# Six modulation blocks per layer moved from the projections to the end of the solve and the state chain

**Profiler page.** How to read it: one execution, slowest core, us unless ns; L and a number is a source line. 1 busy time by engine, 2 the same in 40 slices (tenths; PEclk the granted TensorE clock), 3 DMA queues, 4 the chain that set the end, 5 groups by cost and what they waited for, 6 DMA issues and landing times.

```text
span 1092.9 us, 23311 instructions
## 1 busy us (share of the span) xinstructions
PE 1071.7 (98%) x9652; PEld 985.7 (90%) x9652; DVE 845.5 (77%) x1245; ACT 582.8 (53%) x894; POOL 125.8 (12%) x142
## 2 busy tenths in 40 slices
PE   8999999999999999999999999999999999999997
PEld 7889988787789999999989999888878999999997
DVE  4798998685577898987758899968756878888763
ACT  2266567622464666663455575782327566666533
POOL 0100000056002000001120000002540200000001
PEclk8999999999999999999999999999999999999999
DMA  9946555443246566667955546451614465555651
GB/s 366 355 178 227 169 180 225 171 155 137 85 166 270 179 237 224 240 235 272 328 168 193 193 160 222 164 202 58 230 59 193 154 258 178 184 189 193 230 195 39
DMA packets 41748, 214.81 MB, mean 197 GB/s; under 512 B 8096, under 2 KB 8736, under 8 KB 22336
## 3 DMA queue, kind: packets, MB, share of 16 engines
q1 hardware_dynamic: 30144, 171.65, 43.1%
q0 software_dynamic: 11520, 41.95, 10.9%
HBM read 212.01 MB, written 1.05 MB: 195 GB/s over the span
## 4 chain that ended last, share of the span: by engine, by line
PE 91%; DVE 4%; DMA 3%; issue 1%; ACT 1%; SPq 0%; DVEq 0%; ACTq 0%
PE ps L1794 18%; PE ps L1792 18%; PE ps L1793 18%; PE ps L1982 6%; PE ps L1986 6%; PE ps L1980 5%; PE ps L1812 5%; PE ps L2091 2%; PE ps L1751 2%; DMA mring<-wmod_dram 2%; DMA R<-wmod_dram 1%; DVE macc L1119 1%; PE ps L2263 1%; PE ps L2082 1%; PE ps L2007 1%
## 5 line engine op out<-in xcount | busy, mean ns | idle before, releaser
L972 ACT ACTIVATE WH<-ring 128x1024 fp32r<-128x1024 f32 x144 | 151.9, 1060 | 165.2 <-PE ps L1794 157.2
L1641 DVE TENSOR_TENSOR WLO<-ring,WH 128x1024 fp32r<-128x1024 f32 x144 | 175.4, 1231 | 68.7 <-ACT WH L972 68.7
L1794 PE MATMUL ps<-HH,WLO 128*128 128x256 f32 x736 | 208.1, 283 | 0.0
L1793 PE MATMUL ps<-HL,WH 128*128 128x256 f32 x736 | 206.7, 281 | 0.0
L1792 PE MATMUL ps<-HH,WH 128*128 128x256 f32 x736 | 205.0, 279 | 0.0
L1794 PEld LDWEIGHTS ps<-HH,WLO 128*128 128x128 f32 x736 | 138.7, 188 | 0.0
L1792 PEld LDWEIGHTS ps<-HH,WH 128*128 128x128 f32 x736 | 138.5, 188 | 0.0
L1793 PEld LDWEIGHTS ps<-HL,WH 128*128 128x128 f32 x736 | 138.0, 188 | 0.0
L567 POOL DMA_DIRECT2D mring<-wmod_dram x80 | 43.4, 542 | 764.1 <-DVE macc L1119 459.5
L1119 DVE SCALAR_TENSOR_TENSOR macc<-mring,sm,macc 128x1024 f32<-128x1024 f32 x70 | 96.4, 1378 | 19.8 <-DMA mring<-wmod_dram 17.6
L1794 PE MATMUL ps<-GH,WLO 128*128 128x256 f32 x384 | 108.3, 282 | 0.0
(11 more groups left out here) (404 smaller groups left out, 2543.4 us busy)
## 6 DMA issues: line engine op xcount, KB each, us to landing
ring<-wmain_dram SPq DMA_DIRECT2D x150, 1024.0 KB, 4.9
mring<-wmod_dram POOLq DMA_DIRECT2D x80, 512.0 KB, 5.2
G<-wmod_dram SPq DMA_DIRECT2D x3, 1024.0 KB, 9.4
R<-wmod_dram SPq DMA_DIRECT2D x2, 1024.0 KB, 16.9
TK<-wmod_dram SPq DMA_DIRECT2D x2, 1024.0 KB, 19.9
X<-x_t_dram SPq DMA_DIRECT2D x1, 1024.0 KB, 5.2
R<-wmod_dram SPq DMA_DIRECT2D x2, 512.0 KB, 12.2
y_dram<-H SPq DMA_DIRECT2D x4, 256.0 KB, 2.1
```

Of the source, the lines that this page charges most:

```text
L972: A(WH[:, n % 2, part], ring[:, b, part], ACT.Copy).then_inc(hi_ready, 1)
L1641: V.tensor_tensor(WLO[:, n % 2, part], ring[:, b, part], WH[:, n % 2, part].bitcast(F32), ALU.subtract).then_inc(lo_ready, 1)
L1793: MM(out, w_high[:, at], low, start=False, stop=False, skip_group_check=True)
L1794: return MM(out, w_low[:, at], high, start=False, stop=stop, skip_group_check=True)
```

**Timings so far.**

| what | value |
|---|---|
| time, median of 3 runs | 1097.99 us (1096.27 to 1100.43) |
| profiled execution, its own time | 1094.45 us |
| its span | 1092.9 us |
| TensorE matmuls busy | 1071.7 us (98%) |
| VectorE busy | 845.5 us (77%) |
| ScalarE busy | 582.8 us (53%) |
| GpSimd busy | 125.8 us (12%) |
| `mring` transfers | 80, 5.2 us from issue to landing (median) |
| chain that ended last, TensorE's share | 91% |

**Computes.**

```python
for l in range(DEPTH):                       # DEPTH = 2
    mod = (c_act @ w_mod[l] + b_mod[l])[:, None, :]
    sh1, sc1, gt1, sh2, sc2, gt2 = jnp.split(mod, 6, axis=-1)
    h = rmsnorm(x, norm1_g[l]) * (1 + sc1) + sh1
    z = h @ w_cat                            # gates and three branches
    ya = rglru_branch(...)                   # gated linear recurrence
    yb = diff_attention(...)                 # two softmax maps per head
    yc, v_first = rwkv7_mix(...)             # recurrent state, in chunks
    merged = (sigmoid(zg0) * (ya @ w_merge_a[l]) + sigmoid(zg1) * (yb @ w_merge_b[l])
              + sigmoid(zg2) * (yc @ w_merge_c[l]))
    x = x + gt1 * (merged @ w_out[l])
    h2 = rmsnorm(x, norm2_g[l]) * (1 + sc2) + sh2
    x = x + gt2 * conv_gated_mlp(h2, ffn_up[l], ..., ffn_down[l])
return rmsnorm(x, final_g)
```

**Patch.** In the projection stage three calls of `mod_beside(2)` are taken out in each layer (not the same three in both). Six blocks are added behind: one after the solve, five in the chain over the chunks. GpSimd's issues are put at other places to match. One pair of blocks in layer 0 stands before `mod_vector(6 * l + 2)` instead of after it. Which eight blocks belong to which sum stays as it was.

```diff
 # GpSimd
-                m1 = m0 + 16
-                mod_blocks(m0 + 2, m1)
+                mod_blocks(m0 + 2, m0 + 10)
                 for i, x in enumerate(POOL_LOW):
...
                     if i < 7:
-                        mod_blocks(m1 + i, m1 + i + 1)
+                        mod_blocks(m0 + 10 + i, m0 + 11 + i)
...
-                mod_blocks(m1 + 7, m1 + 8)
+                mod_blocks(m0 + 17, m0 + 24)
                 add_squares(2 * l + 1)
-                mod_blocks(m1 + 8, 66 if l == 0 else m0 + 32)
+                mod_blocks(m0 + 24, 66 if l == 0 else m0 + 32)
 # VectorE, projections
-                mod_beside(2)
                 early_low(3)
...
                 shift(G[:, 6:10, :], R_, 4, l, 6)
-                if l:
-                    mod_beside(2)
                 early_low(7)
...
                     half_pairs_low(4, 6)
-                    mod_beside(2)
                 half_pairs_low(6, 7)
...
-                    if b == 1 or b == 3:
+                    if b == 3:
                         mod_beside(2)
 # VectorE, before the solve
                 dve_chunks(16, 17)
+                mod_beside(0 if l else 2)
                 mod_vector(6 * l + 2)
-                mod_beside(0 if l else 2)
                 dve_chunks(17, 18)
 # VectorE, after the solve and in the chain
+                mod_beside(1)
                 for n in range(4):
                     dst = (RKm if n < 2 else RBm)[:, n % 2]
...
                     if c:
                         dve.wait_ge(u_mm, 3 * l + c)
                         V.tensor_tensor(WY[rows, tt, :], ps[rows, 4, :], WY[rows, tt, :], ALU.add).then_inc(u_ready, 1)
+                        mod_beside(1 if c < NCH - 1 else 2)
...
                         dve_chunks(27 + c, 28 + c)
-                        if c == 1:
+                        if c:
                             mod_beside(1)
```

**Predicted.** The prediction took TensorE to bound the kernel where the change acts. Its sum was 1097.99 + 5.7 (stand) + 2 x 0.5 (chain) - 0.7 (projection) = 1104.0 us, slower by 0.55%, range 1098.0 to 1108.0 us.

**After the run.** Change in run time: +0.79%.

| | before | after |
|---|---|---|
| time, median | 1096.29 us | 1104.77 us |
| ratio to before, 95% interval | | 1.0079 [1.0052, 1.0106] |
| profiled execution, its own time | 1094.45 us | 1108.22 us |
| its span | 1092.9 us | 1106.6 us |
| TensorE matmuls busy | 1071.7 us (98%) | 1077.0 us (97%) |

The change made the kernel slower by 0.79%. Ratios leave out executions disturbed by a lower granted clock, so they can differ a little from the quotient of two medians. The profiled execution after is 13.7 us longer than the one before; 3.5 us of it arise before the first place that matters here (YB is written at 199.95 us instead of 196.43 us), and two kernels of the experiments whose code is the same as the changed one up to there write YB at 196.49 us and at 199.44 us.

The account below looks back on a forecast made before the run.

Parts of the forecast that it names:

- The stand of TensorE: Layer 0, third modulation sum: TensorE waits for blocks seven and eight from 198.05 to about 203.7 us, plus 5.7 us.
- The chain: Chain of both layers: three to four more blocks, last update 1 to 2 us later, mostly hidden; 0.5 us lost per layer.
- The solve: Solve stage: the order of issues against blocks stays the same as before; no term in the sum.
- The projection: Projection stages, six blocks per layer off VectorE: gains at most TensorE's 0.9 us wait in layer 1; 0.7 us in the sum.
- The way to the other side: Layer 0's blocks seven and eight are added before TensorE needs them and the projection returns its whole 0.9 us: 1097 us.

**Why the prediction was right, and where its sum was not.**

The forecast was 1104.0 us, slower by 0.55%; measured were 1104.77 us and 1.0079 [1.0052, 1.0106]. **The main cause is that in layer 0 blocks seven and eight of the third modulation sum were added only after the YB writes and one weight chunk: TensorE, which runs in order, stood 6.2 us for them (a gap of 0.4 us before) and then ran at half clock, which cost 3.5 us more.** With only this pair put back into the projection the kernel took 1094.71 us against 1096.39 us of the kernel before (ratio 0.999 [0.9954, 1.0027]); with only this wait added to the kernel before it took 1104.90 us (1.0067 [1.0029, 1.0105]).

- **The stand of TensorE, forecast at 5.7 us: right.** It was read from the slot's end in the trace before (201.01 + 2.67 us) against the start of the sum (198.05 us). Measured: 6.20 - 0.38 = 5.8 us. For layer 1 no loss was forecast at this sum, and there was none (a gap of 0.38 us before and after).
- **The clock behind the stand: not in the sum, and the term that was missed.** The forecast took TensorE to go on at its old speed. The granted clock was 0.50 from 207.4 to 212 us, and the way from the sum to the solve took 13.57 instead of 10.04 us. With useless matmuls in the place of the stand the clock stayed at 1.00, that way took 10.07 us, and the kernel took 1098.67 us against 1095.12 us (1.0022 [1.0002, 1.0042]).
- **The chain, forecast at 0.5 us per layer: too much.** The chain of layer 0 took 33.5 us after and 33.4 us before, with 4.8 us more work on VectorE; in layer 1 it took 32.2 and 32.1 us. The forecast counted three to four added blocks where the code adds five, four inside the chain and one just behind it. It put the delay of the chain's last update at 1 to 2 us, and 1.25 us was right, but TensorE's filling hid all of it: the update still ended 0.06 us ahead of the product that needs it. Only VectorE itself waited on a transfer (1.8 us just behind the chain), and TensorE's next sum came 19.3 us behind the chain in both kernels.
- **The solve, forecast as unchanged: within 0.5 us.** It took 0.5 us less in layer 0 and 0.5 us more in layer 1.
- **The projection, forecast at a gain of up to 0.9 us, 0.7 in the sum: nothing came.** That 0.9 us wait is unchanged. In the trace before, VectorE itself waited 2.0 us for ScalarE's root shortly ahead of it, and after the change it still does. VectorE's work in the projection and attention stage of layer 1 fell by 6.6 us (153.7 to 147.1 us busy), and 4.4 us of that turned into longer waits for ScalarE's high parts (560 to 735 us; first line before, second after):

```profile
DVE RLO L1198 <- ACT WC L702: 3.0, 2, 1.6
```

```profile
DVE RLO L1197 <- ACT WC L701: 7.4, 4, 2.5
```

- **The way to the other side (the two blocks are there in time, 1097 us): did not occur in the changed kernel, but the run with the pair put back is that case, at 1094.7 us.**

So the direction and the mechanism of the stand were right, and that the total came within 0.8 us was in part luck. The forecast change was 6.0 us and the measured one 8.5 us: 3.5 us of clock were left out and 0.7 us of gain were taken off that did not exist, while 0.9 us too much were put in for the chain. What brought the total near is its start, 1097.99 us, the median of three runs, which lies 1.7 us above the 1096.29 us measured over twenty. The terms as measured in the traces, 5.8 + 3.5 + 0.1 us, make 9.4 us against 8.5 us by the medians. The 0.5 us by which the solve of layer 0 was shorter goes the same way; the rest is not resolved within the interval.

**What to carry to other kernels.**

When work is taken off an engine that does not set the pace, ask first by when its result is wanted and by whom: here two blocks of 1.3 us, moved behind one deadline of an in-order engine, cost all that was lost, and the ten others per run moved without a change of time that the runs resolve. To price a stand of TensorE, add what the clock loses behind it, which here was more than half of the stand again. Where the work moved to, look how much room is left: in the chain the added blocks used up the 1.2 us that its last update had. To find out whether the stand or the clock behind it counts, fill the stand with useless matmuls of the same length, and look in the trace how long they really are.

**What the runs showed that was not expected.**

TensorE was busy without a listed wait from 207.39 us on, yet its clock was 0.50 until 214 us, 0.59 in the microsecond after and 1.00 in the next; in that stretch it did the short matmuls of the sum and transposes. In the profiled execution of the kernel before with the wait added (span 1115.7 us, more than its median) the clock fell to half a second time, from about 279 to 313 us in the chain of layer 0, with no wait of TensorE over 1.1 us near it (before and after have such a wait, of 1.0 and 1.1 us, at the same place, and their clock stayed full):

```profile
290.00:300.00 10.00, 10.00 (x67) 8.26 (x66) 4.40 (x5) 2.66 (x5) 0.59 (x1) 0.50 0.15 54
300.00:310.00 10.00, 10.00 (x35) 7.66 (x35) 3.21 (x4) 0.00 (x0) 0.00 (x0) 0.50 0.00 0
```

What set that off was not tried. Also, a call of a 256-column matmul on f32 operands is two matmuls of 0.22 us in the trace (26 calls, 52 records, 11.46 us).
